# Exponentials of tile m+1 ahead of the copies of tile m-1 on ScalarE, in an attention stage

## What was changed

At each step m, ScalarE does the exponentials of tile m+1 first and the copies of tile m-1 after them. Before, the copies came first. At the last step, m = 15, there is no tile m+1, and the order is unchanged.

```diff
                 exps(0)
                 for m in range(16):
                     if m + 1 < 16:
-                        if m > 0:
-                            copies(m - 1)
                         exps(m + 1)
-                    else:
+                    if m > 0:
                         copies(m - 1)
                 copies(15)
```

## The program it belongs to

```python
def mla_attend(q_lat, q_pe, keys_c, keys_pe, q_pos, k_pos):
    s = (jnp.einsum('bthr,bsr->bhts', q_lat, keys_c) + jnp.einsum('bthd,bsd->bhts', q_pe, keys_pe)) * MLA_SCALE
    s = jnp.where(k_pos[None, :] <= q_pos[:, None], s, -jnp.inf)
    pr = jax.nn.softmax(s, axis=-1)
    return jnp.einsum('bhts,bsr->bthr', pr, keys_c)
```

## The kernel as it stood

| | before |
|---|---|
| median of 3 runs | 2675.53 us (2675.33 to 2681.04) |
| profiled execution, its own time | 2684.95 us |
| its span | 2682.8 us |
| granted TensorE clock, mean over the span | 0.988 |
| TensorE matmul busy | 2601.0 us (97%) |
| VectorE busy | 1104.6 us (41%) |
| ScalarE busy | 588.2 us (22%) |
| stretch 1338 to 1660 us (attention pairs): TensorE, VectorE, ScalarE busy | 303.17, 161.70, 128.48 us of 322.00 |

### Its profile

One profiled execution on the slowest core, in us unless ns is written; L12 is line 12 of the kernel. 1 busy time (PEld: TensorE's weight loads), 2 busy tenths in 40 slices (PEclk: granted clock), 3 DMA queues, 4 the chain that ended last, 5 costly groups with the idle time before them and its releaser, 6 DMA issues.

```text
span 2682.8 us, 42285 instructions
## 1 busy us (share of the span) xinstructions
PE 2601.0 (97%) x16925; PEld 2433.3 (91%) x16925; DVE 1104.6 (41%) x2047; ACT 588.2 (22%) x1290; POOL 809.5 (30%) x432
## 2 busy tenths in 40 slices
PE   8999789999999999999999998998999999999998
PEld 8999756999999999999677777777999999999998
DVE  4447733422222222254546444556742222222224
ACT  3003521210111011131234334552211001100113
POOL 1006601433333333323000001334453333333330
PEclk9999899999999999999999999998999999999999
DMA  3124300211111111111000003872121111111101
GB/s 98 48 56 149 111 28 24 87 48 44 45 44 47 47 47 47 39 55 28 23 17 21 20 17 135 271 269 66 55 64 48 48 47 47 47 47 47 47 23 63
DMA packets 191168, 168.65 MB, mean 63 GB/s; under 512 B 16036, under 2 KB 180134, under 8 KB 186829
## 3 DMA queue, kind: packets, MB, share of 16 engines
q1 hardware_dynamic: 172926, 115.33, 14.7%
q0 software_dynamic: 7584, 41.98, 4.5%
q10 hardware_dynamic: 10551, 9.83, 1.1%
HBM read 157.97 MB, written 9.36 MB: 62 GB/s over the span
## 4 chain that ended last, share of the span: by engine, by line
PE 89%; DVE 6%; DMA 1%; PEld 1%; ACT 1%; POOL 1%; issue 1%; PEldq 0%; SPq 0%; ACTq 0%; DVEq 0%; POOLq 0%
PE psum L1993 27%; PE psum L2009 26%; PE psum L509 9%; PE psum L1833 7%; PE psum L2033 3%; PE psum L2209 3%; PE psum L2159 2%; PE psum L2299 2%; PE psum L2221 1%; PE psum L2149 1%; PE psum L2244 1%; PE psum L2136 1%; DVE Zr L432 1%; PE psum L2140 1%; PE psum L2139 1%
## 5 line engine op out<-in xcount | busy, mean ns | idle before, releaser
L1509 DVE TENSOR_TENSOR X<-psum,X 128x344 f32<-128x344 f32 x384 | 197.7, 516 | 472.6 <-PE psum L2009 472.6
L1993 PE MATMUL psum<-Gr,Mr 128*128 128x344 f32 x1536 | 366.7, 320 | 0.8 <-DVE Zr L432 0.8
L2009 PE MATMUL psum<-Zr 128*128 128x344 f32 x2304 | 365.9, 320 | 1.2 <-DVE X L1509 1.2
L2009 PE MATMUL psum<-Zr,Mr 128*128 128x344 f32 x2304 | 365.7, 320 | 0.0
L1993 PE MATMUL psum<-Gr,Zr 128*128 128x344 f32 x1536 | 365.4, 320 | 0.0
L2009 PEld LDWEIGHTS psum<-Zr 128*128 128x128 f32 x2304 | 363.4, 188 | 1.5 <-DVE X L1509 1.5
L2009 PEld LDWEIGHTS psum<-Zr,Mr 128*128 128x128 f32 x2304 | 363.5, 188 | 0.0
L1039 ACT ACTIVATE Zr<-M 128x344 fp32r<-128x344 f32 x192 | 94.4, 492 | 1180.1 <-DVE M L1497 1180.1
L782 POOL TENSOR_TENSOR Mr<-W,ones 128x1024 fp32r<-128x1024 f32 x72 | 138.0, 1916 | 577.9 <-PE psum L1993 200.1
L782 POOL TENSOR_TENSOR Zr<-W,ones 128x1024 fp32r<-128x1024 f32 x75 | 143.4, 1912 | 516.7 <-PE psum L2009 232.9
L1993 PEld LDWEIGHTS psum<-Gr,Mr 128*128 128x128 f32 x1536 | 266.0, 188 | 1.4 <-DVE Zr L432 1.1
(11 more groups left out here) (361 smaller groups left out, 3505.3 us busy)
## 6 DMA issues: line engine op xcount, KB each, us to landing
W<-in_w_up SPq DMA_DIRECT2D x64, 512.0 KB, 4.1
W<-in_w_down SPq DMA_DIRECT2D x64, 512.0 KB, 3.5
W<-in_w_in SPq DMA_DIRECT2D x26, 512.0 KB, 4.0
W<-in_w_out SPq DMA_DIRECT2D x20, 512.0 KB, 4.1
Z<-in_x_prompt SPq DMA_DIRECT2D x8, 512.0 KB, 7.0
M<-kq_scratch ACTq DMA_DIRECT2D x8, 512.0 KB, 4.8
out_y_p<-Z SPq DMA_DIRECT2D x8, 512.0 KB
M<-decay_scratch SPq DMA_DIRECT2D x6, 512.0 KB, 3.5
```

Of the source, the lines that this page charges most:

```text
L1509: dve.tensor_tensor(x[:, m, blk(b)], bank[v % DBANKS][:, 0:TB], x[:, m, blk(b)], ALU.add)\
L1993: mm = pe.matmul(bank[v % DBANKS][:, 0:TB], w[:, k, :], r[:, k, blk(b)], start=(k == 0 and c == 0), stop=(k == KD - 1 and c == 2))
L2009: mm = pe.matmul(bank[v % DBANKS][:, 0:TB], w[:, k, :], r[:, k, blk(b)], start=(k == 0 and c == 0), stop=(k == KH - 1 and c == 2))
```

## A guess before measuring

The prediction took attention to be bound by TensorE where the change acts. Delays of about 2.95 us a pair, 11.8 us over four, were cut to 10.5 us for overlap: 2675.5 + 10.5 = 2686.0 us, between 2680.0 and 2690.0.

## Measured

New time over old: 1.0112, so slower.

| | before | after |
|---|---|---|
| median (4 runs each) | 2678.28 us | 2707.16 us (2699.78 to 2719.30) |
| ratio, 95% interval | | 1.0112 (1.0086 to 1.0138) |
| profiled execution, its own time | 2684.95 us | 2719.30 us |
| its span | 2682.8 us | 2717.2 us |
| attention stretch in it, first scores to first instruction of the next stage | 1339.20 to 1660.82: 321.62 us | 1339.28 to 1698.14: 358.86 us |

The kernel became slower by 28.9 us in the medians. The two profiled executions are 34.4 us apart, and their attention stretches 37.2 us, so the whole loss lies in the stage that was changed. The profiled execution of after is the slowest of its four.

What follows compares the result with a forecast made beforehand.

Steps and rivals of the forecast that it cites:

- The exponentials gain nothing, because they wait for the maxima anyway.: On ScalarE, exponentials of tile m+1 gain nothing by standing first; 53 of 64 found their engine idle until VectorE's reduction.
- Tile 6 loses 0.95 us and tile 14 loses 0.9 us, because the transposes wait for the bank that the late copy frees.: TensorE's transposes wait for the PSUM bank freed by the first copy: 0.95 us at tile 6, 0.9 us in the second head.
- Tile 8 loses 0.7 us, tiles 4 and 12 lose 0.2 us each.: At tile 8 the copies of tile 7 fall behind an exponential, 0.7 us; tiles 4 and 12 lose 0.2 us each.
- 2.95 us: The predicted delays of one pair of heads in attention, summed: about 2.95 us, over four pairs 11.8 us.
- Some of the 11.8 us should overlap with waits that are there already, so 10.5 us.: Over four pairs of heads, the 11.8 us of delays partly overlap with existing waits, leaving 10.5 us.
- The sum is made of waits only.: In attention, the forecast added only delays at single tiles: about 2.95 us a pair, 11.8 us over four pairs.

## Looking back

### Why the prediction had the direction right and the size wrong

The main cause of the measured loss: the copies of the transposed weights come later, TensorE has to wait for them at the even ones of the sixteen tiles (0 to 15) of a pair of heads, and behind the longest of these waits, at tiles 6 and 14, its clock falls. That the late copies at the even tiles are the cause is shown by a kernel with the copies first at the even tiles alone, which took 2678.29 us, as long as before (2679.63 us beside it). The waits are 16 us of the attention stretch, shown by a kernel with the new order and unneeded transposes in the gaps of tiles 6 and 14, whose stretch was 15.95 us longer than before at a clock of 0.99. The lower clock is most of the rest: 28.9 us of loss in the medians against 19.4 us with that filler, so about 10 us, a rough figure, as the executions of after lie between 2699.78 and 2719.30 us. In the profiled execution, the slowest of four, the stretch was 358.86 us against 337.57 us with the filler, so there it was 21 us. An estimate from the clock alone agrees: it stood at 0.92 over 361 us after and at 0.98 over 323 us before, and 0.08 of 361 us less 0.02 of 323 us is 22 us. The 19.4 us of the filler kernel's medians are 3.4 us more than the growth of its stretch in the profile, and why is open.

The prediction was 2686.0 us, 10.5 us more than before; 2707.16 us was measured, 28.9 us more than before and outside its range of 2680 to 2690 us. Point by point:

- *The exponentials gain nothing, because they wait for the maxima anyway.* Right. ScalarE idled 3.14 us before the exponential of tile 7 and did the copies, which were ready, behind it. Where exponentials stood first at the odd tiles alone, the time was that of before (ratio 0.9995, 0.9983 to 1.0006).
- *Tile 6 loses 0.95 us and tile 14 loses 0.9 us, because the transposes wait for the bank that the late copy frees.* Right, in mechanism and size: the gaps grew from 1.36 to 2.33 us and from 1.86 to 2.84 us in the second pair, by 0.97 and 0.98 us.
- *Tile 8 loses 0.7 us, tiles 4 and 12 lose 0.2 us each.* Mis-sized: with the copies put first again at tiles 6 and 14 alone, 0.85 us was left at tile 8 and 0.33 us in the transposes of tile 12. In a pair without any low clock all waits together cost 4.05 us, not 2.95 us.
- *Some of the 11.8 us should overlap with waits that are there already, so 10.5 us.* Wrong, nothing was hidden: at tiles 6 and 14 the wait that was there already grew by the whole delay of the copy, and four times 4.05 us is 16.2 us. The waits alone were enough to leave the range: the kernel with the new order and the filler, in which no low clock followed the long gaps, took 2696.22 us.
- *The sum is made of waits only.* This is the step that failed most. It took a microsecond of waiting as costing a microsecond, and gave the clock no term. Behind gaps of 1.28 to 1.86 us the clock had stood at 1.00 in all eight places of the profile before; behind the same gaps at 2.29 to 2.93 us it was at 0.50 for some microseconds in all eight of after, and the ten value products behind the first gap of the second pair took 3.78 us in place of 2.32 us. With the exponentials first at tiles 6 and 14 alone, where eight gaps grew by 8.2 us in sum, the stretch grew by 17.6 us.

That it is the idling which lowers the clock, and not the wait, is shown by the filler: the transposes still waited for the copy, the idle time ahead of them was 0.52 to 1.18 us, and the clock fell behind none of the eight. The mean clocks of its four executions were 0.988 to 0.991, those of after 0.980 to 0.989. The filler in the order of before changed nothing (ratio 0.9997, 0.9986 to 1.0007). The Trainium skill says of the clock in "TensorE: Matmul & The Clock Gate", Part 1: The HAM clock gate, that throttled is the resting state and that activity of TensorE releases it; the trace agrees, with 1.00 behind the filled gaps and 0.50 behind the idle ones.

What stays open: the clock is also low at the beginning of pairs. At the first pair it was low in every kernel here. At the other three, where TensorE has two gaps of 0.40 to 0.73 us in every kernel, it was low once before, three times in after and in the kernel with only tiles 6 and 14 restored, but once in the filler kernel, which has the order of after. Whether the changed order has a part in that isn't shown. It cost about 1 us each time: before, the pair with it took 89.99 us and the one without it 89.04 us; with the filler it was 94.34 and 93.09 us. So about 2 of the 21 us may belong there.

### What to carry to other kernels

Between two pieces of work on an engine, put first the one whose input is ready first, if the other must wait for its input anyway; here the copies fitted into the time in which the exponential waited for its maxima. Work that frees a buffer is on the path of the engine that fills that buffer, also where its result is wanted much later. Where TensorE is the bound and nearly gapless, as here, price a longer gap by more than its length: look what the clock does behind gaps of that size in the profile, and where none is so long, leave the range open upwards.

### What the runs showed of the hardware

- Gaps of TensorE that grew by about a microsecond each cost about two. With the long gaps at tiles 6 and 14 alone, in otherwise the order of before, 8.2 us of longer gaps gave 17.6 us, with the clock at 0.50 behind six of the eight.
- Equal gaps don't always give the same clock: in that kernel it stayed at 1.00 behind one gap of 2.29 us and one of 2.84 us. It fits that four executions of after lay between 2699.78 us at a mean clock of 0.989 and 2719.30 us at 0.980.
- With transposes whose output nobody uses in the gap, the clock stayed up: it was 1.00 behind sixteen of them, 1.93 us, in a gap behind which it was 0.50 without them.
